# Expert weights in 8 KB runs, gather and scatter as single-pass products of a rounded part and the rest

## The chip, the cores and the metric

One core of one Trainium2 chip runs the whole program in one launch. The metric is the device time of one execution in microseconds; lower is better.

## What is computed

The reference is a small network over 512 tokens of width 1024 in float32: a mixer layer (a two-way state-space scan and a gated branch), then an expert layer, then two transformer layers. The change lies in the expert layer, whose reference is this:

```python
def expert_choice_ffn(xn, router_w, w_gate, w_up, w_down):
    cap = CAPACITY_FACTOR * n // N_EXPERTS            # 64 tokens an expert, 16 experts
    logits = jnp.einsum('bnd,de->ben', xn, router_w).astype(jnp.float32)
    aff = jax.nn.softmax(logits, axis=1)
    gate, idx = lax.top_k(aff, cap)
    xg = jax.vmap(lambda xs, ix: xs[ix])(xn, idx)
    hid = jax.nn.silu(jnp.einsum('becd,edf->becf', xg, w_gate)) * jnp.einsum('becd,edf->becf', xg, w_up)
    y = jnp.einsum('becf,efd->becd', hid, w_down) * gate[..., None].astype(xn.dtype)
    scatter = lambda ix, ys: jnp.zeros((n, d), ys.dtype).at[ix.reshape(-1)].add(ys.reshape(-1, d))
    return jax.vmap(scatter)(idx, y)
```

Each expert picks its 64 best tokens. Its three matrices are 1024 x 1024 float32, 4 MB each, so the 16 experts bring 201 MB of weights. The result is added to the residual through a gain.

## The kernel before

Activations are kept transposed, features on the 128 partitions and the 512 tokens along the free axis; eight tiles hold the 1024 features. Each stage is a block with one program an engine, and the engines meet at the block's end. Order between engines is by semaphores written out by hand; the class `Ring` numbers the uses of PSUM banks (`vacant` waits for the reader of the last use, `filled` for the writer), and `Stream` does that for weight buffers.

**Weights.** The experts go in eight pairs. A pair has 24 pieces of 1 MB: three matrices (g, u, d), four quarters q, two experts e. A piece is 2 blocks of 128 rows; in HBM a matrix lies row after row, so a partition gets two runs of 4 KB, 512 KB apart (`piece_source`, line 1469). There are 17 buffers (`EARLY`): 3 in `xm`, loaded while the mixer ends, 6 in `ring` and 8 in `kept`, loaded while the router runs. From piece 17 on SP waits, in the order of the pieces, until TensorE has told that the piece 17 places earlier is used (`load_expert_piece`, line 1476; the issue is L1479). All loads are on SP's queue.

**Router** (line 1498). TensorE makes the logits. VectorE finds each expert's 64 best tokens by eight rounds of max and replace on a 16 x 512 tile, numbers them (`pos`) and builds `pick`, a 0/1 matrix of 512 tokens by 128 slots for the first pair (`pick_pair`, L1493). Beside that TensorE turns the normalised tokens, and ScalarE copies them from PSUM to `xf_tok`, tokens on partitions (L1595).

**Experts** (line 1649). For each pair TensorE runs, in this order: the g and u matrices (`matrix`, L1723; 64 slots stationary, 512 weight columns moving, the two experts in the two column halves of the array, in full float32, two records a product); `gather` of the next pair (L231: 32 full float32 products of `xf_tok` and `pick`, 128 columns each, which leave the chosen tokens already transposed); `placed`, four transposes of the gate-weighted picks; `turn`, eight transposes of the hidden rows; `scatter` of the previous pair (L1757: eight full float32 products of 512 columns, one a feature tile); the d matrix. In the last pair the scatter stands between the quarters of d. After the loop comes the scatter of the last pair.

ScalarE takes silu of g (L1795), copies the gathered tokens to `xg` (L1787), `placed` to `put` (L1803), the turned rows to `ht` (L1808) and y to `yslot` (L1814). VectorE multiplies the hidden rows (L1838), builds the pick two pairs ahead, and adds each scattered tile to the residual (L1823). GpSimd multiplies pick by the affinities into `gates` (L1853, two buffers). PSUM: four banks for g and u, two for d, two (`mix_banks`) for everything else, in an order listed beforehand:

```python
    mixed = [("xg", 0, 0), ("xg", 0, 1)]
    for i in range(PAIRS):
        mixed += [("xg", i + 1, hh) for hh in (0, 1)] * (i + 1 < PAIRS) + [("put", i)] + [("ht", i, hh) for hh in (0, 1)]
        mixed += [("sc", i - 1, m) for m in range(KD)] * (i > 0)
    mixed += [("sc", PAIRS - 1, m) for m in range(KD)]
```

Tensors have a float32r twin over the same bytes (`r32`). A product of two float32r operands is a single pass, one record. The mixer and the layers already use it: an operand is split into a rounded part and the rest, and the partial products are added up in PSUM.

Of the kernel before, what the change touches and what calls it, by code (L numbers as in the profile page):

```python
# [12 lines left out]
P = 128  # L13
# [1451 lines left out]
EARLY = IN_XM + IN_RING + KEPT  # L1465
EXPERT_PIECES = [(n, i, q, e) for i in range(EXPERTS // 2) for n in ("g", "u", "d") for q in range(PIECES_A_MATRIX) for e in (0, 1)]


def piece_source(I, key):

    n, i, q, e = key
    w = {"g": I["w_gate"], "u": I["w_up"], "d": I["w_down"]}[n]
    return w[2 * i + e].rearrange("(q j p) n -> p q j n", q=PIECES_A_MATRIX, j=ROWS_A_PIECE)[:, q, :, :]


def load_expert_piece(core, sp, b, key, dst):

    b.pieces.vacant(sp, key)
    sp.dma_start(dst.rearrange("p (j n) -> p j n", j=ROWS_A_PIECE), piece_source(core.ins, key)).then_inc(b.pieces.put(key), 16)  # L1479
# [10 lines left out]
def pick_pair(dve, core, b, p):  # L1490

    pair = [P, TT, 2, CAP]
    return dve.tensor_tensor(b.pick[:, p % 2, :, :].rearrange("p t (e s) -> p t e s", s=CAP),  # L1493
                             core.c("slot").unsqueeze(1).unsqueeze(1).broadcast_to(pair),
                             b.pos[:, :, 2 * p:2 * p + 2].unsqueeze(3).broadcast_to(pair), ALU.is_equal)


def router(core, ctx, b):
# [14 lines left out]
    work = core.sb("work", [EXPERTS, T], ctx)  # L1513
    best = core.sb("best", [EXPERTS, 8], ctx)
    names = ["rw_in", "rw_zero", "root_done", "scaled", "xf_done", "act_routed", "routed"]
    rw_in, rw_zero, root_done, scaled, xf_done, act_routed, routed = (sem(n) for n in names)
# [5 lines left out]
    with nc.Block() as block:  # L1522
# [51 lines left out]
        @block.scalar  # L1574
        def _(act):
            act.activation(warm[:, :], core.c("eps6"), ACT.Sqrt)
            core.banks.filled(act, "rms")
            act.activation(rstd[:, :], core.ps("rms")[:, :], ACT.Sqrt, bias=core.c("eps6"))\
               .then_inc(core.banks.done("rms"), 1)
            act.drain().then_inc(root_done, 1)  # L1580
            for k in range(KD):
                act.wait_ge(scaled, k + 1)
                act.activation(xf[:, k, :], xf[:, k, :], ACT.Identity, bias=core.mod[:, 3 * KD + k, 0:1])\
                   .then_inc(xf_done, 1)
            core.banks.filled(act, "strips")
            act.activation(strips[:, :], core.ps("strips")[:, :], ACT.Identity).then_inc(core.banks.done("strips"), 1)
            act.drain().then_inc(act_routed, 1)
            act.wait_ge(routed, ROUTED["top"])
            for t in range(TT):
                act.activation(aff[:, t, :], aff[:, t, :], ACT.Exp, bias=top[:, t:t + 1], accum_out=den[:, t:t + 1])  # L1590
            act.drain().then_inc(act_routed, 1)
            for t in range(TT):
                for hh in (0, 1):
                    core.banks.filled(act, ("xt", t, hh))
# [49 lines left out]
        @block.gpsimd  # L1644
        def _(pool):
            pool.memset(rw[:, :, :], 0.0).then_inc(rw_zero, 1)


def experts(core, ctx, b):
# [12 lines left out]
    ys = core.sb("yslot", [2 * CAP, 2, D], ctx)  # L1662
    y_of = lambda i: ys[:, i % 2, :]
    put_of = lambda i: b.put[:, i % 2, :]
    gates = core.sb("gates", [P, 2, TT, P], ctx)
    xg_done, silu_done, hid_done, ht_done, y_done, pick_done, gates_done = (
        sem(n) for n in ("xg_done", "silu_done", "hid_done", "ht_done", "y_done", "pick_done", "gates_done"))
# [5 lines left out]
    mixed = [("xg", 0, 0), ("xg", 0, 1)]  # L1673
    for i in range(PAIRS):
        mixed += [("xg", i + 1, hh) for hh in (0, 1)] * (i + 1 < PAIRS) + [("put", i)] + [("ht", i, hh) for hh in (0, 1)]
        mixed += [("sc", i - 1, m) for m in range(KD)] * (i > 0)
    mixed += [("sc", PAIRS - 1, m) for m in range(KD)]
# [12 lines left out]
    with nc.Block() as block:  # L1690
# [6 lines left out]
        def _(pe):  # L1697
            to_tell = []

            def gather(i):  # L1700
                for hh in (0, 1):
                    key = ("xg", i, hh)
                    mix_banks.vacant(pe, key)
                    for m in range(4):
                        last = product(pe, mix_ps(key)[:, m * P:(m + 1) * P],
                                       [every(b.xf_tok[:, t, :], 4 * hh + m) for t in range(TT)],
                                       [b.pick[:, i % 2, t, :] for t in range(TT)])
                    last.then_inc(mix_banks.put(key), 1)
# [34 lines left out]
            def placed(i):  # L1743
                pe.wait_ge(gates_done, i + 1)
                mix_banks.vacant(pe, ("put", i))
                for t in range(TT):
                    last = pe.transpose(mix_ps(("put", i))[:, t * P:(t + 1) * P], gates[:, i % 2, t, :], core.c("ident"))
                last.then_inc(mix_banks.put(("put", i)), 1)

            def scatter(i, tiles=range(KD)):  # L1750
                if 0 in tiles:
                    pe.wait_ge(y_done, 2 * i + 2)
                    pe.wait_ge(ht_done, 2 * i + 2)
                for m in tiles:
                    key = ("sc", i, m)
                    mix_banks.vacant(pe, key)
                    pe.matmul(mix_ps(key)[:, :], y_of(i)[:, m * P:(m + 1) * P], put_of(i), start=True, stop=True)\  # L1757
                        .then_inc(mix_banks.put(key), 1)

            gather(0)  # L1760
            for i in range(PAIRS):
# [12 lines left out]
                pe.wait_ge(ht_done, 2 * i + 2)  # L1774
                matrix("d", i, d_banks, d_ps, ht,
                       (lambda q: scatter(PAIRS - 2, (2 * q, 2 * q + 1))) if i == PAIRS - 1 else None)
                while to_tell:
                    pe.drain().then_inc(to_tell.pop(0), 1)
            scatter(PAIRS - 1)

        @block.scalar
        def _(act):
            def gathered(i):
# [6 lines left out]

            gathered(0)
            for i in range(PAIRS):
                for hh in (0, 1):
                    gu_banks.filled(act, ("g", i, hh))
                    act.activation(hid[:, 512 * hh:512 * hh + 512], gu_ps(("g", i, hh))[:, :], ACT.Silu)\  # L1795
                       .then_inc(gu_banks.done(("g", i, hh)), 1)
                    act.drain().then_inc(silu_done, 1)
                if i + 1 < PAIRS:
                    gathered(i + 1)
# [3 lines left out]
                act.activation(put_of(i), mix_ps(("put", i))[:, :], ACT.Identity).then_inc(mix_banks.done(("put", i)), 1)  # L1803
                act.drain()
                for hh in (0, 1):
# [4 lines left out]
                    act.drain().then_inc(ht_done, 1)  # L1810
                for hh in (0, 1):
                    key = ("d", i, hh)
                    d_banks.filled(act, key)
                    act.activation(y_of(i)[:, 512 * hh:512 * hh + 512], d_ps(key)[:, :], ACT.Identity).then_inc(d_banks.done(key), 1)  # L1814
                    act.drain().then_inc(y_done, 1)

        @block.vector
        def _(dve):
# [6 lines left out]

            def pick(i):
                if i >= 2:
                    dve.wait_ge(gates_done, i - 1)
                    mix_banks.filled(dve, ("xg", i - 2, 1))
# [3 lines left out]
            for i in range(PAIRS):  # L1833
                for hh in (0, 1):
                    dve.wait_ge(silu_done, 2 * i + hh + 1)
# [6 lines left out]
                if i:  # L1842
                    scatter(i - 1)
            scatter(PAIRS - 1)

        @block.gpsimd
        def _(pool):
            for i in range(PAIRS):
                if i:
                    pool.wait_ge(pick_done, i)  # L1850
                if i >= 2:
                    mix_banks.filled(pool, ("put", i - 2))
                pool.tensor_tensor(gates[:, i % 2, :, :].rearrange("p t (e s) -> p t e s", s=CAP),  # L1853
                                   b.pick[:, i % 2, :, :].rearrange("p t (e s) -> p t e s", s=CAP),
# [924 lines left out]
def build_program(nc, ins, out):  # L2779
    ctx = ExitStack()  # L2780
    with ctx:
        core = Core(nc, ctx, ins)
        a, b = Shared(), Shared()
        with ExitStack() as early_ctx:
# [22 lines left out]
            with ExitStack() as moe_ctx:  # L2807
                b.xf_tok = core.sb("xf_tok", [P, TT, D], moe_ctx)
                b.pick = core.sb("pick", [P, 2, TT, P], moe_ctx)
# [113 lines left out]
def lay_out(x):  # L2923
# [37 lines left out]
    for n in ("router_w", "w_gate", "w_up", "w_down"):  # L2961
        g[n] = f(n)[0]
# [21 lines left out]
```

## Time and profile before

| | us |
|---|---|
| three runs | 3335.8, 3330.38, 3336.05; median 3335.8 |
| the profiled execution, its own time | 3330.46 |
| its span in the trace | 3328.7 |

| engine | busy us | share of the span |
|---|---|---|
| TensorE, products (PE) | 3159.6 | 95% |
| TensorE, weight loads (PEld) | 2258.8 | 68% |
| VectorE (DVE) | 1371.3 | 41% |
| ScalarE (ACT) | 1074.8 | 32% |
| GpSimd (POOL) | 328.7 | 10% |

Busy times of products overlap, since matmuls are pipelined, so 95% does not mean that TensorE works at its peak. The granted TensorE clock is 0.978 of full speed over the span. Times in the trace count from the start of the span; the 1.8 us between span and device time lie around it. The stage of the experts runs from 742 to 1228 us, the router ahead of it from 705 to 742.

### The profile page before, as it was taken

How to read it: one execution, taken by the hardware profiler on the slowest of the kernel's cores; microseconds unless marked ns; L12 is line 12 of the kernel's file. 1: busy time of each engine (PE TensorE's matmuls, PEld its weight loads, DVE VectorE, ACT ScalarE, POOL GpSimd, SP SyncE). 2: the span in 40 equal slices, each digit the busy share in tenths (PEclk: the TensorE clock that was granted, in tenths of full speed). 3: DMA queues.
4: the chain of work that ended last, by engine and by line, in shares of the span. 5: the costliest groups of instructions: out<-in, count | busy, mean ns of one | idle time of the engine just before them, and what ended most of it. 6: DMA issues, size and time to landing. Idle time of an engine off the chain costs nothing.

```text
span 3328.7 us, 38122 instructions
## 1 busy us (share of the span) xinstructions
PE 3159.6 (95%) x15150; PEld 2258.8 (68%) x15150; DVE 1371.3 (41%) x1843; ACT 1074.8 (32%) x1791; POOL 328.7 (10%) x262
## 2 busy tenths in 40 slices
PE   6989999979999999999999999998999999999998
PEld 3867777854444437775778688886776677868886
DVE  5676344340101135554334633334555333543333
ACT  3245332221100024455333322213445533232222
POOL 2455020000000000111110000000111210000000
PEclk9989999979999999999999999999999999999999
DMA  6011533449999972120222232233211122322222
GB/s 223 26 51 51 177 129 115 162 190 363 409 409 409 409 275 75 51 66 13 76 64 89 80 98 89 87 95 87 65 51 52 45 70 76 102 76 89 96 84 73
DMA packets 266257, 436.76 MB, mean 131 GB/s; under 512 B 9696, under 2 KB 180192, under 8 KB 265312
## 3 DMA queue, kind: packets, MB, share of 16 engines
q1 hardware_dynamic: 266080, 434.32, 37.1%
q8 instruction: 122, 2.00, 0.3%
q14 instruction: 55, 0.45, 0.0%
HBM read 432.19 MB, written 2.10 MB: 130 GB/s over the span
## 4 chain that ended last, share of the span: by engine, by line
PE 56%; DVE 3%; ACT 2%; DVEq 1%; issue 0%; DMA 0%; ACTq 0%; SPq 0%
PE bank L2262 47%; PE bank L2323 2%; PE bank L2340 2%; PE bank L2359 1%; PE bank L2299 1%; PE bank L1898 1%; DVE ring_r L2592 1%; PE bank L2354 1%; PE bank L2329 1%; ACT ring_r L2459 1%; DVE layers_norm_rstd L1930 1%; DMA ring<-in_w_in 0%; DVE layers_negmax L2626 0%; DVEq L2627 0%; DVE x L1933 0%
## 5 line engine op out<-in xcount | busy, mean ns | idle before, releaser
L2262 PE MATMUL bank<-experts_x_hi_r,ring_r 128*128 128x512 f32 x1720 | 576.5, 400 | 7.0 <-DVE ring_r L2592 7.0
L2262 PE MATMUL bank<-x_r,ring_r 128*128 128x512 f32 x1376 | 545.8, 397 | 0.0
L2592 DVE TENSOR_TENSOR ring_r<-ring,ring_r 128x2048 fp32r<-128x2048 f32 (+2 forms) x162 | 324.5, 2003 | 421.0 <-ACT ring_r L2459 420.0
L2459 ACT ACTIVATE ring_r<-ring 128x2048 fp32r<-128x2048 f32 (+2 forms) x162 | 272.5, 1682 | 476.3 <-PE bank L2262 456.4
L2262 PEld LDWEIGHTS bank<-experts_x_hi_r,ring_r 128*128 128x128 f32 x1720 | 323.8, 188 | 109.3 <-issue 25.7
L2262 PE MATMUL bank<-ring_r 128*128 128x512 f32 (+1 forms) x1224 | 387.5, 377 | 0.0
L2262 PE MATMUL bank<-layers_work_r,ring_r 128*128 128x512 f32 x1312 | 387.1, 396 | 0.0
L2262 PEld LDWEIGHTS bank<-x_r,ring_r 128*128 128x128 f32 x1376 | 259.1, 188 | 62.9 <-issue 1.4
L2771 POOL TENSOR_TENSOR layers_p<-layers_p,layers_recip 128x512 f32<-128x512 f32 (+2 forms) x160 | 145.0, 923 | 1560.9 <-DVEq L2636 1560.9
L2262 PEld LDWEIGHTS bank<-layers_work_r,ring_r 128*128 128x128 f32 x1312 | 246.0, 188 | 67.7 <-issue 7.9
L2262 PEld LDWEIGHTS bank<-ring_r 128*128 128x128 f32 x1224 | 224.1, 189 | 46.4
L2262 PE MATMUL bank<-layers_heads_out_r,ring_r 128*128 128x512 f32 x576 | 199.1, 395 | 0.0
L1080 DVE TENSOR_TENSOR ring_r<-ring,ring_r 128x2048 fp32r<-128x2048 f32 x32 | 77.7, 2430 | 191.1 <-ACT ring_r L1073 191.0
L1838 DVE TENSOR_TENSOR experts_hid<-experts_hid,bank 128x512 f32<-128x512 f32 x16 | 11.0, 687 | 330.8 <-PE bank L1723 330.8
L2752 DVE TENSOR_TENSOR layers_work<-layers_table,bank 128x512 f32<-128x512 f32 x44 | 30.2, 687 | 279.4 <-PE bank L2262 275.4
L2510 ACT ACTIVATE layers_p<-bank,layers_negmax 128x512 f32<-128x512 f32 x128 | 86.8, 683 | 175.0 <-DVEq L2630 174.7
L1174 PE MATMUL bank<-x_r,ring_r 128*128 128x512 f32 x384 | 124.5, 401 | 2.7 <-DVE mixer_ada_rows L1326 2.7
L2262 PEld LDWEIGHTS bank<-layers_heads_out_r,ring_r 128*128 128x128 f32 x576 | 108.1, 188 | 25.7
L1073 ACT ACTIVATE ring_r<-ring 128x2048 fp32r<-128x2048 f32 x32 | 61.3, 1916 | 192.6 <-PE bank L1174 188.0
L1723 PE MATMUL bank<-mixer_kept,experts_xg 128*64 128x512 f32 x480 | 119.0, 593 | 2.0 <-issue 1.5
L2626 DVE TENSOR_REDUCE layers_negmax<-bank 128x1 f32<-128x512 f32 x128 | 82.4, 685 | 92.6 <-PE bank L2329 48.7
L2323 PE MATMUL bank<-layers_work 64*128 64x512 f32 (+2 forms) x384 | 100.0, 597 | 3.9 <-issue 1.8
(400 smaller groups left out, 4790.7 us busy)
## 6 DMA issues: line engine op xcount, KB each, us to landing
ring<-in_w_in SPq DMA_DIRECT2D x74, 1024.0 KB, 5.3
ring<-in_w_ffn_in SPq DMA_DIRECT2D x44, 1024.0 KB, 5.1
mixer_kept<-in_w_up SPq DMA_DIRECT2D x33, 1024.0 KB, 18.4
mixer_kept<-in_w_down SPq DMA_DIRECT2D x28, 1024.0 KB, 18.6
mixer_kept<-in_w_gate SPq DMA_DIRECT2D x27, 1024.0 KB, 18.6
ring<-in_w_gate SPq DMA_DIRECT2D x24, 1024.0 KB, 18.5
ring<-in_w_down SPq DMA_DIRECT2D x23, 1024.0 KB, 18.4
ring<-in_w_ffn_out SPq DMA_DIRECT2D x32, 704.0 KB, 4.5
```

Source lines behind the costliest of these rows:

```text
L1073: act.activation(r32(mixer_hi(core, p)), mixer_raw(core, p), ACT.Identity).then_inc(a.rounded, 1)
L1080: dve.tensor_tensor(r32(raw), raw, r32(mixer_hi(core, p)), ALU.subtract).then_inc(core.halves.put(MIXER_PIECES[p]), 1)
L1174: last = pe.matmul(out, r32(x), r32(y), start=half == 0 and k == step == 0, stop=half == 1 and k == 3 and step == 2)
L1723: mm = pe.matmul(ps((n, i, hh))[half, :], tokens[:, k, half], weight(key)[:, j * D + 512 * hh:j * D + 512 * hh + 512], start=k == 0, stop= ...
L2262: last = pe.matmul(out, lhs, rhs, start=start and k == 0, stop=stop and k == len(pairs) - 1)
L2323: last = pe.matmul(core.ps(key)[:, 0:nb * P], tile(left, a)[r, q], tile(right, a)[r, lo * P:(lo + nb) * P], start=True, stop=kind != "ml")
L2340: last = pe.transpose(core.ps(key)[:, b * P:(b + 1) * P], p[:, slot(u, j), b * P:(b + 1) * P], core.c("ident"))
L2459: act.activation(r32(whole(key, hi_at(i, key))), whole(key, raw_at(i, key)), ACT.Identity).then_inc(slab_round, 1)
L2510: act.activation(p[:, s, :], core.ps(key)[:, :], ACT.Exp, bias=bias, scale=SCALE[u[0]], accum_out=total)\
L2592: dve.tensor_tensor(r32(tile), tile, r32(hi), ALU.subtract).then_inc(done, 1)
L2626: dve.tensor_reduce(col, core.ps(key)[:, :], AX.X, ALU.max)
L2771: pool.tensor_tensor(p[:, s, 0:w], p[:, s, 0:w], recip[:, s:s + 1].broadcast_to([P, w]), ALU.mult)\
```

## The change

- The host lays each expert matrix out anew: a piece is one block of 1 MB in which a partition's 2048 numbers, 8 KB, stand together. Each load then moves one run of 8 KB a partition where it moved two of 4 KB. Buffers, order and waits of the loads stay.
- The router's ScalarE copies each token tile twice, as it is and rounded to float32r (`xf_hi`), and GpSimd puts the rest (`xf_tok` less `xf_hi`, float32r) in the place of `xf_tok`.
- `gather` makes token rows: 16 single-pass products of 512 columns, `pick` (0 and 1, exact) with the rounded part and with the rest. ScalarE copies the rows to `hid`, `turn_rows` transposes them (eight transposes, after the first quarter of the previous pair's d), and ScalarE copies those to `xg`.
- `put` becomes 0 and 1: ScalarE adds up each row while it copies (the slot's gate, `gate_col`) and then takes the sign. ScalarE multiplies y by the gate into a rounded `y_hi`, VectorE makes the rest `y_lo`, and `scatter` runs two single-pass products a tile.
- TensorE's order in a pair is now g, u, `placed`, two scatter tiles of the previous pair, `turn`, `gather`, d, with `turn_rows` and three and three scatter tiles after the first three quarters of d.
- `gates` has one buffer, `y_hi` and `y_lo` one each; `work` shares the strips' memory; the program reserves less scratch memory for DMA.

The diff, cut to its core:

```diff
@@ piece_source, load_expert_piece
-    return w[2 * i + e].rearrange("(q j p) n -> p q j n", q=PIECES_A_MATRIX, j=ROWS_A_PIECE)[:, q, :, :]
+    return w[2 * i + e:2 * i + e + 1, q].rearrange("a p n -> (a p) n")
...
-    sp.dma_start(dst.rearrange("p (j n) -> p j n", j=ROWS_A_PIECE), piece_source(core.ins, key)).then_inc(b.pieces.put(key), 16)
+    sp.dma_start(dst, piece_source(core.ins, key)).then_inc(b.pieces.put(key), 16)
@@ router, scalar
-                    act.activation(b.xf_tok[:, t, hh * 512:hh * 512 + 512], core.ps(("xt", t, hh))[:, :], ACT.Identity)\
+                    act.activation(b.xf_tok[:, t, half], core.ps(("xt", t, hh))[:, :], ACT.Identity)
+                    act.activation(r32(b.xf_hi[:, t, half]), core.ps(("xt", t, hh))[:, :], ACT.Identity)\
                        .then_inc(core.banks.done(("xt", t, hh)), 1)
+                act.drain().then_inc(tok_rounded, 1)
@@ router, gpsimd
+            for t in range(TT):
+                pool.wait_ge(tok_rounded, t + 1)
+                pool.tensor_tensor(r32(b.xf_tok[:, t, :]), b.xf_tok[:, t, :], r32(b.xf_hi[:, t, :]), ALU.subtract)
@@ experts, order of the two mixed banks
     for i in range(PAIRS):
+        mixed += [("put", i)] + scattered(i - 1, SCATTER[0]) * (i > 0) + both("ht", i)
+        mixed += (both("xr", i + 1) + both("xg", i + 1)) * (i + 1 < PAIRS)
+        mixed += (scattered(i - 1, SCATTER[1]) + scattered(i - 1, SCATTER[2])) * (i > 0)
+    mixed += scattered(PAIRS - 1, range(KD))
@@ experts, tensor
             def gather(i):
                 for hh in (0, 1):
+                    key, cols = ("xr", i, hh), slice(512 * hh, 512 * hh + 512)
+                    mix_banks.vacant(pe, key)
+                    for t in range(TT):
+                        chosen = r32(b.pick[:, i % 2, t, :])
+                        pe.matmul(mix_ps(key)[:, :], chosen, r32(b.xf_hi[:, t, cols]), start=t == 0, stop=False)
+                        last = pe.matmul(mix_ps(key)[:, :], chosen, r32(b.xf_tok[:, t, cols]), start=False, stop=t == TT - 1)
+                    last.then_inc(mix_banks.put(key), 1)
+            def turn_rows(i):
+                for hh in (0, 1):
                     key = ("xg", i, hh)
+                    pe.wait_ge(rows_done, 2 * i + hh + 1)
                     mix_banks.vacant(pe, key)
                     for m in range(4):
-                        last = product(pe, mix_ps(key)[:, m * P:(m + 1) * P], ...)
+                        last = pe.transpose(mix_ps(key)[:, m * P:(m + 1) * P], every(xrows[:, :], 4 * hh + m), core.c("ident"))
...
-                    pe.matmul(mix_ps(key)[:, :], y_of(i)[:, m * P:(m + 1) * P], put_of(i), start=True, stop=True)\
+                    pe.matmul(mix_ps(key)[:, :], r32(every(y_hi[:, :], m)), r32(put_of(i)), start=True, stop=False)
+                    pe.matmul(mix_ps(key)[:, :], r32(every(y_lo[:, :], m)), r32(put_of(i)), start=False, stop=True)\
                         .then_inc(mix_banks.put(key), 1)
...
+                placed(i)
+                if i:
+                    scatter(i - 1, SCATTER[0])
+                turn(i)
                 if i + 1 < PAIRS:
                     pe.wait_ge(pick_done, i + 1)
                     gather(i + 1)
-                placed(i)
-                turn(i)
-                if 0 < i < PAIRS - 1:
-                    scatter(i - 1)
                 pe.wait_ge(ht_done, 2 * i + 2)
+                matrix("d", i, d_banks, d_ps, ht, lambda q, i=i: among_down(i, q))
@@ experts, scalar
+                act.activation(put_of(i), mix_ps(("put", i))[:, :], ACT.Identity, accum_out=gate_of(i))\
+                   .then_inc(mix_banks.done(("put", i)), 1)
+                act.drain()
+                act.activation(r32(put_of(i)), put_of(i), ACT.Sign)
...
+                    act.activation(r32(y_hi[:, 512 * hh:512 * hh + 512]), d_ps(key)[:, :], ACT.Identity, scale=gate_of(i))
+                    act.drain().then_inc(act_half, 1)
@@ experts, vector
+            def rest_of_y(i):
+                for hh in (0, 1):
+                    key, cols = ("d", i, hh), slice(512 * hh, 512 * hh + 512)
+                    dve.wait_ge(act_half, ACT_HALF["y"] + 4 * i + hh)
+                    dve.scalar_tensor_tensor(out=r32(y_lo[:, cols]), in0=d_ps(key)[:, :], scalar=gate_of(i),
+                                             in1=r32(y_hi[:, cols]), op0=ALU.mult, op1=ALU.subtract)\
+                       .then_inc(d_banks.done(key), 1)
+                    dve.drain().then_inc(y_done, 1)
@@ lay_out
+    for n in ("w_gate", "w_up", "w_down"):
+        rows = f(n)[0].reshape(EXPERTS, PIECES_A_MATRIX, ROWS_A_PIECE, P, D)
+        g[n] = rows.transpose(0, 1, 3, 2, 4).reshape(EXPERTS, PIECES_A_MATRIX, P, EXPERT_PIECE)
```

## Rows read from the trace of the kernel before

**Rows 1.** The page: DMA rate in 40 equal slices of the span, GB/s.

```profile
GB/s 223 26 51 51 177 129 115 162 190 363 409 409 409 409 275 75 51 66 13 76 64 89 80 98 89 87 95 87 65 51 52 45 70 76 102 76 89 96 84 73
```

**Rows 2.** Stretches (us): length, busy by engine (instructions), clock, DMA share, GB/s.

```profile
750.00:755.00 5.00, 4.28 (x28) 2.38 (x29) 0.00 (x0) 1.88 (x2) 0.00 (x0) 1.00 0.01 3
758.00:759.00 1.00, 1.00 (x8) 0.33 (x6) 0.00 (x0) 0.00 (x0) 0.00 (x0) 1.00 0.53 156
900.00:1000.00 100.00, 97.59 (x451) 40.97 (x452) 14.09 (x19) 10.15 (x17) 2.10 (x2) 1.00 1.03 409
1208.00:1209.00 1.00, 1.00 (x6) 0.29 (x4) 0.17 (x1) 0.00 (x0) 0.00 (x0) 1.00 0.49 201
1209.00:1210.00 1.00, 1.00 (x8) 0.35 (x6) 0.00 (x0) 0.00 (x0) 0.00 (x0) 1.00 0.08 33
```

**Rows 3.** Timeline of TensorE over one pair: start, length, engine, line, operation, idle before.

```profile
864.86 4.05 PE L1723 MATMUL bank<-mixer_kept,experts_xg 128*64 128x512 f32 x17 [0.49 <-issue]
...
892.92 7.38 PE L231 MATMUL bank<-mixer_pick,mixer_xf_tok 128*128 128x128 f32 x64 [0.37 <-issue]
...
901.09 1.34 PE L1740 MATMUL bank<-con,experts_hid 128*128 128x128 f32 x8 [0.34 <-ACT experts_xg L1787]
...
902.54 7.87 PE L1757 MATMUL bank<-mixer_put,experts_yslot 128*128 128x512 f32 x16
...
924.78 7.48 PE L1723 MATMUL bank<-ring,experts_xg 128*64 128x512 f32 x33 [0.49 <-issue]
```

**Rows 4.** Table of waits, TensorE and SP: waiter, releaser, us in total, times, longest.

```profile
PE bank L1723 <- DMA mixer_kept<-in_w_up: 0.5, 1, 0.5
...
SPq L1479 <- PE bank L1723: 172.8, 71, 14.3
```

**Rows 5.** Stretches with packets of 2 KB, 12,288 B and 9216 B; packets of the last.

```profile
25.00:50.00 25.00, 16.40 (x87) 4.55 (x81) 17.93 (x21) 7.74 (x16) 3.39 (x2) 0.80 1.05 386
309.50:311.50 2.00, 2.00 (x10) 1.59 (x9) 0.00 (x0) 0.00 (x0) 0.00 (x0) 1.00 0.97 412
...
1476.50:1478.50 2.00, 2.00 (x10) 1.59 (x10) 1.28 (x1) 1.83 (x2) 0.00 (x0) 1.00 0.96 406
...
DMA packets 88, 0.81 MB, mean 406 GB/s; under 512 B 0, under 2 KB 0, under 8 KB 0
```

**Rows 6.** Stretches of the mixer's single-pass products and of the first gather's beginning.

```profile
600.00:700.00 100.00, 100.00 (x433) 80.84 (x432) 39.41 (x40) 25.79 (x26) 0.00 (x0) 1.00 0.36 126
740.00:745.00 5.00, 3.65 (x18) 3.57 (x18) 2.50 (x3) 0.00 (x0) 1.79 (x2) 0.50 0.81 323
```

**Rows 7.** Timeline of the stage's end.

```profile
1212.81 3.65 PE L1723 MATMUL bank<-ring,experts_ht 128*64 128x512 f32 x16
...
1216.51 0.60 ACT L1814 ACTIVATE experts_yslot<-bank 128x512 f32<-128x512 f32 x1 [0.26 <-PE bank L1723]
...
1218.75 7.87 PE L1757 MATMUL bank<-mixer_put,experts_yslot 128*128 128x512 f32 x16 [0.37 <-DVE x L1823]
...
1225.80 1.61 DVE L1823 SCALAR_TENSOR_TENSOR x<-bank,mod,x 128x512 f32<-128x512 f32 x2 [0.36 <-PE bank L1757]
```

**Rows 8.** Groups of instructions by line: busy us, mean ns of one, idle before.

```profile
L1795 ACT ACT_TABLE_LOAD x1 | 1.3, 1283 | 0.1
...
L642 POOL TENSOR_TENSOR ring_r<-ring,ring_r 128x1024 fp32r<-128x1024 f32 x8 | 23.4, 2930 | 1.1
```

**Rows 9.** Timeline of the router's copies and of the first gather.

```profile
725.40 0.60 ACT L1595 ACTIVATE mixer_xf_tok<-bank 128x512 f32<-128x512 f32 x1 [2.53 <-PE bank L1556]
...
728.81 2.09 ACT L1595 ACTIVATE mixer_xf_tok<-bank 128x512 f32<-128x512 f32 x4 [0.26 <-PE bank L1556]
...
742.60 8.95 PE L231 MATMUL bank<-mixer_pick,mixer_xf_tok 128*128 128x128 f32 x64 [1.35 <-PEq L1522]
...
752.26 1.08 PE L1723 MATMUL bank<-xm,experts_xg 128*64 128x512 f32 x4 [0.72 <-ACTq L1789]
```

More of the change, by code:

```diff
@@ L1672, in experts @@
     d_banks.begin([("d", i, hh) for i in range(PAIRS) for hh in (0, 1)])
[L1673 removed]
+    both = lambda name, i: [(name, i, 0), (name, i, 1)]
+    scattered = lambda i, tiles: [("sc", i, m) for m in tiles]
+    mixed = both("xr", 0) + both("xg", 0)
     for i in range(PAIRS):
[L1675 to L1677 removed]
+        mixed += [("put", i)] + scattered(i - 1, SCATTER[0]) * (i > 0) + both("ht", i)
+        mixed += (both("xr", i + 1) + both("xg", i + 1)) * (i + 1 < PAIRS)
+        mixed += (scattered(i - 1, SCATTER[1]) + scattered(i - 1, SCATTER[2])) * (i > 0)
+    mixed += scattered(PAIRS - 1, range(KD))
     mix_banks.begin(mixed)
@@ L1746, in placed, with scatter @@
                 for t in range(TT):
-                    last = pe.transpose(mix_ps(("put", i))[:, t * P:(t + 1) * P], gates[:, i % 2, t, :], core.c("ident"))
+                    last = pe.transpose(mix_ps(("put", i))[:, t * P:(t + 1) * P], gates[:, t, :], core.c("ident"))
                 last.then_inc(mix_banks.put(("put", i)), 1)
-            def scatter(i, tiles=range(KD)):
+            def scatter(i, tiles):
                 if 0 in tiles:
@@ L1769, in _, with rows_of @@
                     gather(i + 1)
-                placed(i)
-                turn(i)
-                if 0 < i < PAIRS - 1:
-                    scatter(i - 1)
                 pe.wait_ge(ht_done, 2 * i + 2)
-                matrix("d", i, d_banks, d_ps, ht,
-                       (lambda q: scatter(PAIRS - 2, (2 * q, 2 * q + 1))) if i == PAIRS - 1 else None)
+                matrix("d", i, d_banks, d_ps, ht, lambda q, i=i: among_down(i, q))
                 while to_tell:
                     pe.drain().then_inc(to_tell.pop(0), 1)
-            scatter(PAIRS - 1)
+            scatter(PAIRS - 1, range(KD))
         @block.scalar
         def _(act):
+            def rows_of(i):
+                for hh in (0, 1):
+                    key = ("xr", i, hh)
+                    mix_banks.filled(act, key)
+                    act.activation(xrows[:, 512 * hh:512 * hh + 512], mix_ps(key)[:, :], ACT.Identity)\
+                       .then_inc(mix_banks.done(key), 1)
+                    act.drain().then_inc(rows_done, 1)
             def gathered(i):
@@ L1810, in _ @@
                     act.drain().then_inc(ht_done, 1)
+                if i + 1 < PAIRS:
+                    rows_of(i + 1)
+                    gathered(i + 1)
                 for hh in (0, 1):
@@ L1843, in _ @@
                     scatter(i - 1)
+                rest_of_y(i)
             scatter(PAIRS - 1)
@@ L1850, in _ @@
                     pool.wait_ge(pick_done, i)
[L1851 to L1854, printed above, removed]
+                    mix_banks.filled(pool, ("put", i - 1))
+                pool.tensor_tensor(gates[:, :, :].rearrange("p t (e s) -> p t e s", s=CAP),
+                                   r32(b.pick[:, i % 2, :, :].rearrange("p t (e s) -> p t e s", s=CAP)),
                                    b.aff[:, :, 2 * i:2 * i + 2].unsqueeze(3).broadcast_to([P, TT, 2, CAP]), ALU.mult)\
```

52 lines of the change are left out of this document (29 added, 23 removed).

## The prediction

> **What bounds the kernel now.** I began with the forty slices of the page: the chain of waits gives shares of the whole span, and the change touches one stage, so it is no help. The GB/s line shows that stage, four slices at 409 and part of a fifth [rows 1]; no other stage moves data at such a rate for so long. The stretches by engine give the edges [rows 2]: the queue is empty at 750 to 755 us, because all 17 buffers are full and TensorE has freed none, data flows again from 758.5 (156 GB/s in 758 to 759), then 409 GB/s at a DMA share of 1.03 until about 1206.5; half of the 16 engines go on to about 1209.2. That is the 192 - 17 = 175 pieces of 1.0486 MB that wait for a buffer: 183.5 MB / 409 GB/s = 448.7 us, and the rows leave 758.5 to 1207 in the mean.
>
> TensorE is the other candidate. One pair of experts takes it from 864.86 to 924.78 [rows 3], 59.9 us; the stream needs 24 pieces = 25.17 MB / 409 = 61.5 us for a pair. So the two run neck and neck: TensorE starts 17 pieces ahead and loses 1.6 us of that lead in each pair. The table of waits says that the lead just lasts: TensorE waited for a weight piece once, for 0.5 us, late in the stage, while the DMA queue waited 172.8 us for TensorE to free buffers [rows 4]. The reader should take from this that faster products alone cannot pay: with TensorE quicker, the stream sets the end, and the stream is quicker only if the longer runs make it so.
>
> **Part 1, one 8 KB run a partition and piece.** The trace before has no saturated stretch of 8 KB packets, so I bound the rate by its neighbours [rows 5]. Packets of 2 KB, queue full: 386 GB/s, or 16 x 2048 / 386 = 84.9 ns a packet and engine. Packets of 4 KB: 409 GB/s, 160.2 ns. Packets of 9216 B (w_mla; 88 of them in 2 us): 406 GB/s at a share of 0.96, so 423 when full, 348.6 ns. Packets of 12,288 B (rowsB): 412 at 0.97, 425. From the first two a packet costs 9.6 ns and 36.8 ns a KB, which puts 8 KB at 310.8 ns; between the second and the third it comes to 310.9. Both give 16 x 8192 / 310.9 = 422 GB/s. I take 422: 183.5 / 422 = 434.8 us, **13.9 us less stream**. Low end 409 (nothing gained; a loss is left out, since in no row do longer packets move more slowly), high end 425 (16.9 us).
>
> **Part 2, TensorE's work a pair.** Gather: 64 records in 7.38 us [rows 3] go; in come 16 single-pass products of 512 columns, at 0.231 us each (433 records in 100 us of the mixer, TensorE never idle [rows 6]) 3.7 us, and 8 transposes, 1.34 us by the eight at 901.09 [rows 3]. Saved 2.3 us. Scatter: 7.87 us for eight tiles [rows 3] become 16 x 0.231 = 3.7 us, but VectorE empties a tile in 0.81 us [rows 7] and there are two banks, so 0.46 to 0.81 a tile; I take 5.2 us in all, saved 2.7. New wait: the turn of the hidden rows stood behind the gather, which covered VectorE's last product; now only the four put transposes and two scatter tiles cover it, and the turn needs both banks back from them. About +1.3 us, from 0 to 3. So 59.9 - 2.3 - 2.7 + 1.3 = 56.2 us a pair, 53 to 59. The stream at 422 needs 59.6. TensorE is off the bound in either case, and its savings are worth nothing beyond the start and the tail below.
>
> What else moves lies beside this. ScalarE: an accumulator read, a Sign and two row copies more a pair, under 3 us on an engine 32% busy; a table reload for Sign would be 1.28 us each way [rows 8], inside the 3.4 us by which TensorE undercuts the stream. Its y copies now stand behind the next pair's gathered copies, which are done after the first quarter of the down matrix, 10 us before y is. VectorE: two more operations of 0.8 us, queued behind the previous pair's scatter tiles, done when the down matrix is. GpSimd: one gates buffer instead of two, refilled in 1 us and needed a pair later. SP issues the same DMAs in the same order past the same waits.
>
> **Part 3, the start.** The router's copies [rows 9] double: ScalarE goes on from 725.40 to about 734 instead of 731, GpSimd follows with four subtractions of 1024 columns at 2.93 us [rows 8], done near 740. The cover is VectorE's top-k chain, which lets the first gather start at 742.60; were GpSimd slowed 1.3-fold, it would end at 743 and cost 1. First gather: 8.95 us and two copies lead to the first weight product at 752.26. New: eight products at half clock (0.50 granted in 740 to 745, the 1.2 GHz level [rows 6]), 3.4 us, eight at full, 1.9, then copy, transposes, copy, about 2.7: first product at 750.7. **1.5 us earlier** (0 to 2.5), and with it the first freed buffer and the stream.
>
> **Part 4, the tail.** Before: last landing 1209.2, the last quarter of the last matrix only at 1212.81 because TensorE is 3.6 us behind [rows 7], done at 1216.46, the last VectorE update done at 1227.41. After: TensorE has been waiting for pieces, and between them fits three scatter tiles of pair 6 (2.0 us); it starts the last quarter 1.0 us after the landing and takes the same 3.65. Then y: a ScalarE copy and a VectorE remainder a half, one after the other, 1.75 us to the first scatter product, 0.75 to the first update, eight updates at 0.82: 9.1 us where it was 10.95. Tail saved: 2.6 + 1.85 = **4.5 us** (2 to 6).
>
> **Sum:** 13.9 + 1.5 + 4.5 = 19.9 us. The profiled execution took 3330.46 us for a span of 3328.7, so 3310.6. The three runs have a median of 3335.8, 5.3 above it, and one of them lies at the profiled level; I put the forecast between, at 3313.
>
> **Rivals.**
> *Most of the per-packet cost is hidden already.* The 4 KB stream has a share of 1.03: packets overlap on their engines, so the 9.6 ns may be partly paid, and the rows at 9 and 12 KB are single transfers that never stood in a backlog. If the rate rises only to 414, the stream loses 5.5 us, and 5.5 + 1.5 + 4.5 = 11.5 gives 3319. Against: those single transfers already ran at 423 to 425 when full. The Trainium skill, "DMA: Bandwidth & Descriptors", section "Why small descriptors are slow (HBM only)", gives an overhead of about 3 cycles a packet beside one cycle for 32 bytes; by an estimate from that page 8 KB packets gain 1.2% over 4 KB ones, so about 5 us, and the sum would be near 11 instead of 19.9. By that rule this rival would hold; the traces' step from 386 to 409 GB/s between 2 and 4 KB is larger than the rule's 2.3%.
> *The rate does not move.* If 409 is a limit of the memory side in a long stream, only start and tail are left: 6.0 us, 3324.5, which is a hair under what can be told apart. The rows at 423 and 425 speak against it, though they last 2 us.
> *Slower: the two shared banks serialise.* Fifteen fills a pair now alternate over two banks between TensorE, ScalarE and VectorE. If no scatter tile overlaps its emptying, each costs 0.46 + 0.3 for a hand-over [rows 7] + 0.81 = 1.57 us, eight of them 12.6 instead of 5.2, and the pair is 63.6 us, 4 over the stream. TensorE then sets the end: 8 x 3.7 = 29.6 us more than before, less 1.5 at the start and 1.85 at the end, 26 us above the profiled time, 3357. It makes the kernel slower from 61.2 us a pair on. Against: before, the same two banks and the same 0.8 us updates left TensorE 7.87 us for eight tiles with next to no idle time [rows 3].
> *The stream goes faster than any row.* If the backlog overlaps long packets by the same 1.03 as short ones, 423 x 1.03 = 435 GB/s and 27 us less stream; TensorE at 56.2 a pair ends at about the same time (750.7 + 464.2 - 8 x 3.7 = 1185), 33 us gained, 3298.
>
> **Chances.** Forecast (420 to 425 GB/s, stream-bound) 0.62; small rise 0.14; no rise 0.11; faster still 0.05; slower 0.08. The measurement tells 0.2%, 6.7 us, from no change. Faster: the forecast, the small rise, the fastest case and a third of the no-rise case, 0.84; same: the rest of the no-rise case, 0.08; slower: 0.08. Range: 3305 (425 GB/s, start and tail at their good ends, from the profiled time) to 3328 (no rise, counted from between the profiled run and the median); outside are the slower rival, the fastest case and a part of the no-rise case, under 0.2.
>
> **What would show it.** In the profile after: 8192-byte packets in the expert stage, GB/s near 422 in its full slices, the stream's end near 1194 and the first layer's start near 1208; TensorE's waits for weight DMAs at about 13 us, in the last pairs (0.5 now), the DMA queue's waits for TensorE shorter; the pair's single-pass products at 0.23 us. The forecast is wrong if the rate stays at 409, if TensorE shows no wait for DMAs (then a pair takes more than I count), or if the first weight product comes after 753.

## The result and the profile after

| | before, us | changed, us |
|---|---|---|
| median of the runs on one chip | 3334.24 (4 runs, 3330.38 to 3336.05) | 3314.23 (4 runs, 3313.22 to 3321.89) |
| the profiled execution | 3330.46 | 3321.89 |
| its span | 3328.7 | 3320.1 |

The ratio is 0.9951, 95% interval 0.9939 to 0.9964: 20.0 us by the medians, 12 to 20 by the interval. Two later sets of runs of the same kernel gave 0.9947 [0.9935, 0.996] and 0.9941 [0.9927, 0.9954].

The profiled execution of after is the longest of its four, so the two spans alone (8.6 us apart) say little. Most of such differences lies outside the stage of the experts: in 13 profiled executions of this study the span less that stage came to 2798.5 to 2812.0 us, whatever the kernel. Inside the stage executions agree better. I measure it from GpSimd's memset of the router's weights to the first load that SP issues for the layers: 522.53 us before, and 508.12, 507.93, 508.09 in three profiles of the changed kernel. **The stage is 14.4 us shorter.** That is the finer ruler (the three profiles lie within 0.2 us; the two of a variant below differ by 1.7), and the readings below use it.

The rate, which answers to [rows 1]. The page of after, DMA rate in 40 slices, and its packets:

```profile
GB/s 224 26 51 51 166 138 114 161 194 359 421 421 421 421 247 64 64 53 32 64 70 101 64 102 89 86 92 92 64 52 40 52 63 77 101 77 89 97 84 73
DMA packets 241679, 436.72 MB, mean 132 GB/s; under 512 B 9696, under 2 KB 180192, under 8 KB 216160
```

Four slices stand at 421 where they stood at 409. Stretches of after (columns as in [rows 2]):

```profile
758.00:759.00 1.00, 1.00 (x8) 0.31 (x6) 0.00 (x0) 0.00 (x0) 0.00 (x0) 1.00 0.87 188
900.00:1000.00 100.00, 92.62 (x417) 36.95 (x415) 15.12 (x21) 10.05 (x17) 1.49 (x1) 1.00 1.01 421
1196.00:1197.00 1.00, 1.00 (x6) 0.34 (x6) 0.83 (x2) 0.00 (x0) 0.00 (x0) 1.00 0.49 197
1197.00:1198.00 1.00, 1.00 (x6) 0.29 (x4) 0.18 (x1) 0.00 (x0) 0.00 (x0) 1.00 0.10 41
1198.00:1199.00 1.00, 1.00 (x8) 0.34 (x6) 0.00 (x0) 0.00 (x0) 0.00 (x0) 1.00 0.00 0
1209.00:1211.00 2.00, 1.95 (x4) 1.12 (x4) 1.34 (x2) 0.00 (x0) 0.00 (x0) 0.50 0.00 0
1217.00:1219.00 2.00, 2.00 (x3) 0.67 (x2) 1.87 (x4) 0.48 (x1) 0.00 (x0) 0.50 0.96 315
```

Read them in three steps: the stream holds 421 at a full share; TensorE, at 97.59 us of 100 in [rows 2], is down to 92.62; the stream thins out near 1197. When the last piece has landed is told by its issue and the time from there to landing. SP's timeline and DMA table, the last issue of after, then of the kernel before:

```profile
1172.39 2.13 SPq L1480 DMA_DIRECT2D ring<-in_w_down  x1
ring<-in_w_down SPq DMA_DIRECT2D x1, 1024.0 KB, 26.0
...
1191.64 2.35 SPq L1479 DMA_DIRECT2D ring<-in_w_down  x1
ring<-in_w_down SPq DMA_DIRECT2D x1, 1024.0 KB, 19.6
```

So the last landing is at 1172.39 + 26.0 = 1198.4, and before it was at 1191.64 + 19.6 = 1211.2; the 1209.2 taken from [rows 2] is where the stream thinned out. Of the stretches above, the last two lines show the granted clock at 0.50, the 1.2 GHz level, at the stage's end, where it was full before.

The table of waits of after, TensorE and SP, beside [rows 4]:

```profile
PE bank L1745 <- DMA mixer_kept<-in_w_up: 9.2, 7, 2.1
...
PE bank L1745 <- DMA ring<-in_w_up: 4.5, 4, 1.3
...
PE bank L1745 <- DMA xm<-in_w_up: 0.5, 1, 0.5
...
SPq L1480 <- PE bank L1745: 168.5, 73, 12.2
```

TensorE now waits 14.2 us for weights (0.5 before), and every one of the twelve waits is for a piece of w_up. None is for w_down, though the d matrix comes last; that matters below.

The timeline of after, TensorE over pairs and at the stage's end, beside [rows 3] and [rows 7]:

```profile
752.49 4.08 PE L1745 MATMUL bank<-xm,experts_xg 128*64 128x512 f32 x17 [0.74 <-ACTq L1826]
...
858.77 4.05 PE L1745 MATMUL bank<-mixer_kept,experts_xg 128*64 128x512 f32 x17 [0.49 <-issue]
...
914.60 5.80 PE L1745 MATMUL bank<-ring,experts_xg 128*64 128x512 f32 x26 [0.49 <-issue]
...
1178.68 3.65 PE L1745 MATMUL bank<-mixer_kept,experts_xg 128*64 128x512 f32 x16 [1.32 <-DMA mixer_kept<-in_w_up]
...
1187.07 4.08 PE L1745 MATMUL bank<-mixer_kept,experts_ht 128*64 128x512 f32 x17 [0.72 <-ACTq L1850]
...
1196.32 3.65 PE L1745 MATMUL bank<-xm,experts_ht 128*64 128x512 f32 x16
...
1202.14 3.65 PE L1745 MATMUL bank<-ring,experts_ht 128*64 128x512 f32 x16
...
1207.47 0.50 PE L1779 MATMUL bank<-mixer_put_r,experts_y_hi_r 128*128 128x512 f32 x1 [1.67 <-DVEq L1876]
...
1215.63 1.00 SPq L2260 DMA_DIRECT2D ring<-in_w_in  x2
1216.43 10.42 PE L2289 MATMUL bank<-layers_p,con 128*128 128x512 f32 x16 [1.86 <-ACT layers_p L2521]
```

A pair that waits for nothing takes 914.60 - 858.77 = 55.8 us, where [rows 3] had 59.9; the stream needs 25.17 MB / 421 = 59.8. The last quarter of d starts at 1202.14, 3.8 us after the last landing, where it was 1212.81 - 1211.2 = 1.6 before.

The stage in three cuts:

| cut | before | after | difference | forecast |
|---|---|---|---|---|
| router's memset to first weight product | 47.11 | 44.98 | -2.1 | -1.5 |
| first weight product to last quarter of d | 460.55 | 449.65 | -10.9 | -13.9 - 2.6 |
| last quarter of d to the layers' first load | 14.87 | 13.49 | -1.4 | -1.9 |

### The profile page after: what moved, and what is told of

Its sections match the earlier page's. It is cut to its first block, busy times and chain, and to the rows that moved or that the text cites. A ratio compares the mean times of both kernels' runs of the same rounds, so it can differ in the third digit from the quotient of the medians.

```text
span 3320.1 us, 37603 instructions
## 1 busy us (share of the span) xinstructions
PE 3131.1 (94%) x14830; PEld 2232.9 (67%) x14830; DVE 1383.3 (42%) x1859; ACT 1096.3 (33%) x1831; POOL 340.4 (10%) x266
## 4 chain that ended last, share of the span: by engine, by line
PE 57%; DVE 3%; ACT 2%; DVEq 1%; issue 0%; DMA 0%; ACTq 0%; SPq 0%
PE bank L2314 47%; PE bank L2375 2%; PE bank L2392 2%; PE bank L2411 1%; PE bank L2351 1%; PE bank L1950 1%; DVE ring_r L2644 1%; PE bank L2381 1%; PE bank L2406 1%; ACT ring_r L2511 1%; DVE layers_norm_rstd L1982 1%; DMA ring<-in_w_in 0%; PE bank L2289 0%; DVE layers_negmax L2678 0%; DVEq L2679 0%
## 5 line engine op out<-in xcount | busy, mean ns | idle before, releaser
L2562 ACT ACTIVATE layers_p<-bank,layers_negmax 128x512 f32<-128x512 f32 x128 | 86.9, 684 | 173.2 <-DVEq L2682 172.8
L1745 PE MATMUL bank<-ring,experts_xg 128*64 128x512 f32 x360 | 95.6, 594 | 8.6 <-DMA ring<-in_w_up 4.5
```

Of the source, the lines that this page charges most:

```text
L1745: mm = pe.matmul(ps((n, i, hh))[half, :], tokens[:, k, half], weight(key)[:, j * D + 512 * hh:j * D + 512 * hh + 512], start=k == 0, stop= ...
L2562: act.activation(p[:, s, :], core.ps(key)[:, :], ACT.Exp, bias=bias, scale=SCALE[u[0]], accum_out=total)\
```

## The experiments

The theory: stream and TensorE bound the stage side by side, so the layout alone and the products alone are worth little; together the stream sets the pace, and TensorE waits. Its rivals: TensorE still sets the end; one part alone makes the gain.

**One part at a time.** `layout_only` is the kernel before with these lines of the change (and the load's target no longer split into two runs), and `products_only` the changed kernel without them:

```diff
-    return w[2 * i + e].rearrange("(q j p) n -> p q j n", q=PIECES_A_MATRIX, j=ROWS_A_PIECE)[:, q, :, :]
+    return w[2 * i + e:2 * i + e + 1, q].rearrange("a p n -> (a p) n")
...
+        g[n] = rows.transpose(0, 1, 3, 2, 4).reshape(EXPERTS, PIECES_A_MATRIX, P, EXPERT_PIECE)
```

> The kernel before with the new layout of the expert matrices alone: 8 KB runs, gather and scatter as they were. Theory (two bounds side by side): TensorE needs 59.9 us a pair before and here, the stream at 421 GB/s 59.8 instead of 61.5, so TensorE sets the end and only its one wait of 0.5 us can go: 0 to 2 us faster, ratio 0.9995 to 1.000. The stage's rate would stand at 421 GB/s only until the buffers are full. Rival (the runs carry the gain by themselves): 14 us faster, ratio about 0.996, last landing and stage's end both 14 us earlier.

> The changed kernel with the matrices laid out as before: 4 KB runs, the new products. Theory: the stream goes at 409 GB/s as before and takes 448.7 us, so start (2 us earlier) and a tail like that of the changed kernel are all that is left: 1 to 5 us faster, ratio about 0.999; TensorE waits for weight pieces for some 25 to 30 us in the stage, more than the 14.2 us of the changed kernel. Rival (the products carry the gain, TensorE at 55.4 instead of 59.9 us a pair): 14 us or more faster, ratio 0.996 or less, with few waits for weights.

Measured: layout_only 1.0002 [0.9993, 1.001], stage 521.82 us; products_only 0.9982 [0.9973, 0.9991], 3 to 9 us where 1 to 5 were expected, stage 519.43. Stretch and waits of layout_only:

```profile
900.00:1000.00 100.00, 97.62 (x461) 42.29 (x461) 14.08 (x19) 8.96 (x15) 2.10 (x2) 1.00 1.01 421
...
SPq L1479 <- PE bank L1723: 330.8, 74, 20.0
```

The rate is the full 421, TensorE is as busy as before, and the DMA queue waits 330.8 us for it instead of 172.8: the faster stream only fills its 17 buffers sooner. Its last piece has landed at 1199.2 (issue at 1181.76, 17.4 us to landing), and the last quarter of d follows 15 us later, at 1214.26. Stretch and waits of products_only:

```profile
900.00:1000.00 100.00, 88.30 (x394) 34.74 (x392) 15.13 (x21) 10.04 (x17) 1.49 (x1) 1.00 1.03 409
...
PE bank L1745 <- DMA mixer_kept<-in_w_up: 11.2, 8, 1.5
...
PE bank L1745 <- DMA ring<-in_w_up: 7.2, 6, 2.2
...
PE bank L1745 <- DMA xm<-in_w_up: 4.7, 4, 1.5
```

The mirror image: 409 GB/s, and 23.1 us of waits (a little under the 25 expected) take up what the products save; start and scatter tail alone get through. In the stage, 0.7 and 3.1 us alone (one profile each, so the 0.7 can't be told from nothing), 14.4 together.

**The changed kernel again, beside them on their chip:** 

> The changed kernel once more beside the others, on the same chip: 16 us faster than before, ratio 0.995, with the stage at 421 GB/s and TensorE waiting 14 us for pieces of w_up.

Measured: 0.9947 [0.9935, 0.996], waits 13.5 us, stage 507.93.

**Work added to TensorE.** If the stream sets the end, TensorE must be able to do more at no cost, up to its waits. `gather_half_twice` issues the products of the first half of each gather twice, `gather_twice` all of them; the second pass starts the sum anew, and the time of the first is all that is added:

```diff
-                    for t in range(TT):
+                    for t in list(range(TT)) * (2 if i and hh == 0 else 1):
```

> The changed kernel with each single-pass product of the first half of every gather from the second pair on issued twice: 8 products more a pair, 8 x 0.231 = 1.85 us, 13 us of TensorE's work over seven pairs, and no other engine or transfer touched. My theory (the stream of weights sets the stage's end, TensorE waits 14 us for pieces in it): the waits fall to 1 to 4 us, the time moves by 0 to +3 us against the changed kernel, ratio to the kernel before 0.995 to 0.996. Rival (TensorE sets the end, its waits only shift): +13 us, ratio near 0.999.

> The changed kernel with all products of every gather from the second pair on issued twice: 16 more a pair, 3.7 us, 26 us over seven pairs. My theory: the waits of 14 us are used up and the rest shows, +9 to +14 us against the changed kernel, ratio to the kernel before 0.998 to 0.999, waits for pieces near 0. Rival (TensorE sets the end): +26 us, ratio near 1.0025. Other rival (TensorE is free anywhere): 0, ratio 0.995.

Measured: gather_half_twice 0.9949 [0.9935, 0.9962], stage 508.23, 0.1 above the changed kernel, with these waits left of the 14.2:

```profile
PE bank L1745 <- DMA mixer_kept<-in_w_up: 1.6, 2, 1.3
PE bank L1745 <- DMA ring<-in_w_up: 1.5, 2, 1.3
```

Thirteen us of products more, and the stage doesn't notice; in the last pair TensorE still waits for u, until 1178.70, as the changed kernel does until 1178.68. gather_twice: 0.9972 [0.996, 0.9984], stage 516.02, 7.9 above, no wait for weights left, and a pair takes 923.74 - 864.29 = 59.5 us, just under the stream's 59.8; here TensorE sets the end, the last quarter starting at 1209.30, 13.9 us behind the last landing (1176.62 + 18.8 = 1195.4). The size missed the expected 9 to 14. From the first weight product to the last quarter 8.9 of the added 25.2 us (3.6 more in each of seven pairs) are left, so 16.3 were absorbed, 2 more than the table of waits lists. A pair of the changed kernel with 4.0 us of listed waits, from 970.43 to 1030.94, is 60.5 long and not 55.8 + 4.0. What is missing fits the way the records end: sixteen products are listed as 3.65 us, but where nothing waits the next ones start 3.45 us after them (802.91 and 806.36), so a wait behind them looks 0.2 us shorter than it is, 2.4 us for twelve waits.

**Run length by itself.** `runs_2kb` has a piece as four runs of 2 KB a partition:

```diff
-        rows = f(n)[0].reshape(EXPERTS, PIECES_A_MATRIX, ROWS_A_PIECE, P, D)
-        g[n] = rows.transpose(0, 1, 3, 2, 4).reshape(EXPERTS, PIECES_A_MATRIX, P, EXPERT_PIECE)
+        rows = f(n)[0].reshape(EXPERTS, PIECES_A_MATRIX, ROWS_A_PIECE, P, 2, 512)
+        g[n] = rows.transpose(0, 1, 2, 4, 3, 5).reshape(EXPERTS, PIECES_A_MATRIX, 4, P, 512)
```

> The changed kernel with its pieces laid out so that a partition gets four runs of 2 KB, 256 KB apart, instead of one of 8 KB; products, order and waits as changed. By the 2 KB row of the trace before (386 GB/s) the 183.5 MB behind the buffers take 475 us where 421 GB/s takes 436: +39 us against the changed kernel, ratio to the kernel before near 1.007, and TensorE's waits for pieces near 50 us. If the rate of 2 KB packets is higher here than in the row of another stage, less. An estimate from the Trainium skill, DMA: Bandwidth & Descriptors, section Why small descriptors are slow (HBM only), about 3 cycles a packet beside one cycle for 32 bytes, scaled from 421: 407 GB/s, +15 us, ratio near 0.9995.

Measured: 1.0053 [1.0039, 1.0067], stage 543.32, 35.2 above the changed kernel. Stretch and packets of runs_2kb:

```profile
900.00:1000.00 100.00, 85.87 (x384) 33.75 (x382) 15.14 (x21) 11.24 (x19) 1.49 (x1) 1.00 1.05 387
...
DMA packets 315407, 436.72 MB, mean 131 GB/s; under 512 B 9696, under 2 KB 180192, under 8 KB 314464
```

387 GB/s in this stage, where [rows 5] had 386 for such packets in another. With that, one stage shows three run lengths: 387, 409 and 421 GB/s for 2, 4 and 8 KB, or 84.7, 160.2 and 311.3 ns a packet and engine. (The distance between a partition's runs changes with their length, 256 and 512 KB and none, so the two aren't told apart here; the same 386 in another stage speaks for the length.) The stream is 183.5 / 387 - 183.5 / 421 = 38.3 us longer where 39 were expected, and TensorE waits 46.5 us for pieces; why the stage grows by 35.2 is told next. The Trainium skill, "DMA: Bandwidth & Descriptors", section "Why small descriptors are slow (HBM only)", has a fixed cost of about 3 cycles a packet; the direction agrees, but the 407 GB/s estimated from it is not what came.

**The lag behind the last landing.** The changed kernel starts the last quarter 3.8 us after the last landing. With all pieces there, what keeps TensorE? Behind the last wait, for u at 1178.68, it has 1202.14 - 1178.68 = 23.5 us to go until then: the last quarter of u, `placed`, `turn`, three quarters of d, all eight scatter tiles and a few waits of under 1 us between them. The stream has eight pieces left, 8 x 1.0486 / 421 = 19.9 us, 3.6 less. So TensorE is idle in u and late in d. (runs_2kb agrees: with its slower stream the last quarter, at 1236.01, is 2.2 us behind the landing at 1219.89 + 13.9 = 1233.8. That is 1.6 less than here, which with 1.0 less behind it, at full clock, leaves 35.7 of the 38.3.) `scatter_in_u` moves the tiles to where TensorE waits:

```diff
-        mixed += [("put", i)] + scattered(i - 1, SCATTER[0]) * (i > 0) + both("ht", i)
+        mixed += scattered(i - 1, range(KD)) * (i > 0) + [("put", i)] + both("ht", i)
...
-                matrix("u", i, gu_banks, gu_ps, xg)
+                matrix("u", i, gu_banks, gu_ps, xg, lambda q, i=i: among_up(i, q))
```

Here `among_up` scatters two, three and three tiles of the pair before after the first three quarters of u, the scatter tiles after `placed` and in d are gone, and VectorE adds them ahead of the hidden products.

> The changed kernel with all eight scatter tiles of the previous pair put between the first three quarters of the u matrix, where TensorE waits for pieces, instead of two after u and six between the quarters of d. Theory (the tail was missed because in the last pair TensorE has 27 us of work after the last u piece and the d pieces take only 20): the six tiles leave that stretch, 4.5 us, so the last quarter of the last d starts 1 to 2 us after the last landing instead of 4.6, and the kernel is 3 to 4 us faster than the changed one, ratio to before about 0.994. TensorE's waits for w_up shrink by what the tiles fill. Rival (the lag at the end comes from the turn and the two shared banks, not from the tiles): same time as the changed kernel, or 0.5 us more a pair since the turn loses the two tiles that covered it.

Measured: 0.9935 [0.9923, 0.9948], 3.9 us under the changed kernel of its chip by the medians (3 to 4 expected); stage 502.57, 5.5 under the changed kernel. Timeline of scatter_in_u:

```profile
1177.52 3.65 PE L1744 MATMUL bank<-mixer_kept,experts_xg 128*64 128x512 f32 x16
...
1185.10 4.08 PE L1744 MATMUL bank<-mixer_kept,experts_ht 128*64 128x512 f32 x17 [1.48 <-ACTq L1849]
...
1195.64 3.65 PE L1744 MATMUL bank<-ring,experts_ht 128*64 128x512 f32 x16
...
1208.15 1.00 SPq L2259 DMA_DIRECT2D ring<-in_w_in  x2
1208.95 7.50 PE L2288 MATMUL bank<-layers_p,con 128*128 128x512 f32 x16 [1.86 <-ACT layers_p L2520]
```

From the last quarter of u to that of d it is 18.1 us instead of 23.5; the last quarter starts 0.1 us after the last landing (1169.51 + 26.0 = 1195.5), and the listed waits fall from 14.2 to 6.0. Of the 5.5 us, 1.0 lies behind the last quarter (12.51 us to the layers' first load instead of 13.49), where this profile kept the full clock.

**The scatter's wait for y, and side by side.** `scatter_in_u_early` lets the first four tiles of a scatter wait for the first half of y alone:

```diff
-                    pe.wait_ge(y_done, 2 * i + 2)
+                    pe.wait_ge(y_done, 2 * i + 1)
...
+                    if m == 4:
+                        pe.wait_ge(y_done, 2 * i + 2)
```

> The kernel that has all scatter tiles of the pair before among the quarters of u (scatter_in_u), with one wait eased: the first four tiles of a scatter wait for the first half of y alone, the other four for both. In the last pair the first scatter product starts one ScalarE copy and one VectorE remainder earlier, about 1 us. My theory (behind the last quarter the tail is a chain copy, remainder, product, update): 0.9 us off the tail against scatter_in_u, ratio to the kernel before 0.993 to 0.9935. Rival (VectorE's eight updates and two remainders, one engine, fill the tail anyway): 0 to 0.3 us.

Measured: 0.9918 [0.9904, 0.9931], far lower than the 0.9 us expected of it explain, on another chip than scatter_in_u; its stage, 504.41, is no shorter than scatter_in_u's 502.57. So the three went onto one chip together:

> The changed kernel as it is, beside the two kernels with the scatter in u, on one chip: ratio to the kernel before 0.995.

> All scatter tiles of the pair before among the quarters of u (scatter_in_u once more): 0.9935, 4 to 6 us under the changed kernel of the same chip.

> The same with the eased wait (scatter_in_u_early once more). If the eased wait is worth what the timeline of its stage's end shows, 0.7 us under the kernel without it (0.993); if it is worth what the two ratios taken on two chips differ by (0.9918 against 0.9935), 5 us.

Measured: 0.9941 [0.9927, 0.9954], 0.9943 [0.993, 0.9955] and 0.9935 [0.9923, 0.9948]; medians 3310.72, 3308.11 and 3306.46 us. **Whole times don't tell the three apart**, and the 4 to 6 us expected of the moved tiles did not show in them. The stage does: 508.09, 504.28 and 503.80, so 3.8 and 4.3 us under the changed kernel here (5.5 in the first profile). The 0.9918 did not repeat, and the eased wait doesn't account for it: it shortens the stretch from the last quarter to the layers' first load by 0.7 us (12.51 at full clock to 11.78 and 11.83; the second profile of scatter_in_u, where the clock fell, has 13.42), but the stages differ by no more than those of one kernel (502.57 and 504.28). Both versions beat the kernel before; that they beat the changed one is shown for the stage, not for the whole time.

## Why the prediction was right, and where it was not

**The bound, and its moving.** Right: stream and TensorE neck and neck, neither part worth much alone (0.7 and 3.1 us of the stage), the stream setting the pace after both, up to the last piece of u. Adding 13 us to TensorE for nothing shows it most directly. Too strong was "its savings are worth nothing beyond the start and the tail", with all 13.9 us put down to the layout: layout_only shows that without those savings the faster stream ends 15 us ahead of TensorE and brings nothing that can be measured. The middle of the stage belongs to both parts together.

**Part 1.** 422 GB/s forecast, 421 measured, 311.3 ns a packet against 310.9. By the rates this leaves 12.8 us less stream instead of 13.9. The rise is 2.9%, where the estimate from the Trainium skill's page named above was 1.2%. The rivals "hidden" (414) and "does not move" fall with it, and so does "faster than any row": the share, 1.03 at 4 KB, is 1.01 at 8 KB, so the overlap did not carry over.

**Part 2.** 56.2 us a pair forecast, 55.8 measured; 13 us of waits forecast, 14.2 listed. The slower rival, the two shared banks, falls: three scatter tiles take 2.2 us of TensorE in the d matrix. That the 56.2 came so near is in part luck, as two of its terms missed and cancelled: in the pair from 858.77 the eight scatter tiles take 1.8 + 2.2 + 2.2 = 6.3 us (from 887.21, 902.40 and 908.22) where 5.2 were counted, and the new wait in the turn, put at 1.3, is 0.2. What was read loosely is where the waits lie: only in u, which has no side work, three in each of the last four pairs, and not spread over the pair.

**Part 3.** 1.5 us forecast, 2.1 measured, inside its bounds; in this execution the first weight product comes at 752.49 only because the router began 2.4 us later.

**Part 4 failed.** "TensorE has been waiting for pieces, and between them fits three scatter tiles ...; it starts the last quarter 1.0 us after the landing": it starts 3.8 after, where it was 1.6 before, and the 2.6 us put down as a saving became a loss of 2.2. Two things were wrong. The lag before was read as 3.6, since 1209.2 was taken for the last landing, which came at 1211.2; only 1.6 us were there to save. And the step compared averages over a pair. The last pair's stretch behind u (23.5 us against 19.9 of stream) would have shown that an engine that waits in one phase can be late in the next. scatter_in_u is that step made true: 0.1 us behind the landing, and the layers' first load at 1208.15, about the 1208 forecast. The other half, y and its scatter, was sized at 1.85 and brought 1.4; it is 2.4 in products_only, where the clock stayed full (14.87 to 12.51).

**The sum.** In the stage, 19.9 us forecast and 14.4 found. 4.8 of the 5.5 are Part 4's landing, 0.8 the stream (from the first weight product to the last landing 13.1 us less, 13.9 forecast), 0.5 the scatter tail; 0.6 better at the start stands against them. That the median, 3314.2, lies so near 3313.0 is thus partly luck: the ratios of the three sets make 16 to 20 us of whole time. Why that is more than the stage's 14.4 stays open; what lies outside the stage scatters by 13.5 us between single executions.

## What to carry to other kernels

Where a transfer and an engine bound a stage within 3% of each other, cost a change as the smaller of the two gains, and expect either half of it alone to bring little (0.7 and 3.1 of 14.4 us here). Then lay the phases of one period against the transfer's pace, and above all the last one: waits in one phase and work behind the last landing stand side by side, and work moved from the second into the first can be free (here the stage lost 3.8 to 5.5 us by it). Measure such a change on its stage between two fixed events, where profiles agreed to 0.2 us in the changed kernel and to 1.7 in scatter_in_u, while whole times of one kernel on one chip spread by up to 11.

## What the hardware showed beyond that

The granted clock fell to 0.50 at the end of the stage in all four profiles of the changed kernel and of gather_half_twice, once among the last scatter tiles and again in the layers' first norm sum; before, it was full in both places. Ahead of the first fall TensorE stands idle 1.67 us for y, then is busy 1.2 us of 2. The fall costs about 1.0 us from the last quarter on (13.41 to 13.49 us against 12.51) and 1.5 to 2.9 in the norm sum (9.04 to 10.42 us against 7.50), a part of the gain given back; the norm sum lies behind the stage as it is measured here. Both profiles of scatter_in_u_early kept the full clock among the tiles and fell to 0.50 in the norm sum (8.95 and 9.06 us). gather_twice, products_only, runs_2kb and one of two profiles of scatter_in_u went through the same order of work at full clock (the other fell in both places), so the order alone doesn't decide; what does was not found. The stretch of after ahead of its first fall, then those of gather_twice at that place, idle much as in after and at 1.00, then both places in the kernel before:

```profile
1207.00:1209.00 2.00, 1.20 (x4) 0.67 (x4) 1.12 (x3) 0.00 (x0) 0.00 (x0) 0.98 0.00 0
...
1214.00:1216.00 2.00, 1.21 (x4) 0.67 (x4) 1.12 (x2) 0.00 (x0) 0.00 (x0) 1.00 0.00 0
1216.00:1218.00 2.00, 1.60 (x5) 0.81 (x6) 1.83 (x4) 0.00 (x0) 0.00 (x0) 1.00 0.00 0
...
1218.00:1220.00 2.00, 1.63 (x4) 0.68 (x4) 1.17 (x3) 0.00 (x0) 0.00 (x0) 1.00 0.00 0
...
1228.00:1230.00 2.00, 1.52 (x4) 0.68 (x4) 1.74 (x4) 1.24 (x3) 0.00 (x0) 1.00 0.46 104
```
